# Decode attention of layer one moved into the first projection, start of both prompt attentions moved ahead, diagonals of the second made by ScalarE

## What was changed

- The projection of layer one makes all q tiles, then all k, then all v. From tile 10 on, each step also spreads one decode row of q over 128 partitions (two products with 8 contraction rows and 512 columns, against a one-hot tile). VectorE multiplies it with the cached keys, which now stay in rows, and sums per head (`dots`). The softmax lies between tiles 51 and 60, and from tile 61 on the cached values are the moving operand, 512 columns wide, with the probabilities of one decode row (16 heads) as weights (`values_a`).
- The new key and value enter as a fourth slot; the per-head blocks of the result are picked out by a mask and a sum on VectorE (`mix_a`), inside the prompt attention, and turned into `oT`.
- The scores of the first unit of each prompt attention are computed before the last tile of the projection ahead of it, and their softmax begins there.
- `diag_a` of VectorE becomes a scalar_tensor_tensor. The three diagonals of each unit in layer two are made by ScalarE, in its own order: exp of a unit, diagonals of the unit before, copy of its probabilities.
- The copies of shifted caches are spread otherwise: 24 in the first projection, 16 in one bunch at its end, 11 in the first MLP, 20 in one bunch ahead of the second, one per block behind it.

```diff
...
+        def a_slot(i):
+            return (cring[:, 0, 0:2 * D], cring[:, 1, 0:2 * D], cring[:, 1, 2 * D:4 * D])[i % NA]
+        def a_arrived(eng, i):
+            eng.wait_ge(a_landed[i % NA], 16 * (i // NA + 1))
+        def a_source(i):
+            if i < NK:
+                g, b0 = i // 4, 2 * (i % 4)
+                src = t[f"cache_a_win{g}"][0, b0:b0 + 2].rearrange("b (p r) a h d -> p r b a (h d)", r=DIL[g][1])
+                return src[:, 0, :, 0, :]
+            st, x, g = (i - NK) // 6, (i - NK) // 3 % 2, i % 3
+            src = t[f"cache_a_win{g}"][0, NJ * st:NJ * st + NJ].rearrange("b (p r) a h d -> p r b a (h d)", r=DIL[g][1])
+            return src[:, 0, :, 1, 512 * x:512 * x + 512]
...
-                if i >= 4 and shifts:
-                    d, s = shifts.pop(0)
+                if i < B_AOUT:
+                    n_copies = 1 if i >= 4 and i % 4 else 0
+                elif B_UP0 <= i < B_BIN:
+                    n_copies = 1 if i % 3 == 0 else 0
+                else:
+                    n_copies = {B_UP0 - 1: 16, B_UP1 - 1: 20}.get(i, 1 if i >= B_UP1 else 0)
+                for d, s in shifts[:n_copies]:
                     sp.dma_start(d, s).then_inc(S["copies_done"], 16)
+                del shifts[:n_copies]
...
+            def a_load(i):
+                if i == 1:
+                    pool.wait_ge(S["bias_done"], 10)
+                    pool.wait_ge(S["gains_turned"], 1)
+                    pool.wait_ge(S["tab_ready"], 5)
+                if NA <= i < NA + NK:
+                    pool.wait_ge(S["qa_read"], 2 * (i - NA) + 2)
+                elif i >= NA + NK:
+                    pool.wait_ge(S["pva_done"], i - NA - NK + 1)
+                src = a_source(i)
+                pool.dma_start(a_slot(i).rearrange("p (b n) -> p b n", b=src.shape[1]), src).then_inc(a_landed[i % NA], 16)
...
-            for u in range(2 * H):
-                pool.wait_ge(S["rc_ready"], u + 1)
-                if u >= 2:
-                    pool.wait_ge(S["probs_turned"], U0 + u - 1)
-                for k in range(3):
-                    ins = nc.gpsimd.tensor_scalar(diag_b[:, u % 2, k, :], ident[:, :], rc2[:, 3 * (u % 4) + k:3 * (u % 4) + k + 1], None, ALU.mult)
-                ins.then_inc(S["diag_ready"], 1)
...
-            r, held = 0, None
-            for blk in range(36):
-                pe.wait_ge(w_landed[blk % NW], 16 * (blk // NW + 1))
-                for half in range(2):
-                    i = 2 * blk + half
-                    tile(blk, half, E_AIN + i, hT).then_inc(S["gemm_done"], 1)
-                    if held is not None:
-                        pe.wait_ge(S["gemm_evac"], E_AIN + held[0] + 1)
-                        rows(r, held[1])
-                        r += 1
-                    g, kind, c = i // 24, i // 8 % 3, i % 8
-                    held = None if kind == 0 else (i, kT[:, g, c, :] if kind == 1 else vtmp[:, i % 2, :])
-            pe.wait_ge(S["gemm_evac"], E_AOUT)
-            rows(r, held[1])
+            def spread_q(n):
+                g, b = n // NB, n % NB
+                pe.wait_ge(S["oneh_ready"], 3)
+                pe.wait_ge(S["rows_evac"], DC * (g + 1))
+                if n >= 2:
+                    pe.wait_ge(S["qa_read"], n - 1)
+                for x in range(2):
+                    mm = pe.matmul(bk[4 + 2 * (n % 2) + x][:, :], oneh[32 * g:32 * g + NB, b, :], rowq[32 * g:32 * g + NB, 512 * x:512 * x + 512],
+                                   start=True, stop=True)
+                mm.then_inc(S["qbc_done"], 1)
+            def values_a(q):
+                st, x, g = q // 6, q // 3 % 2, q % 3
+                a_arrived(pe, NK + q)
+                for j in range(NJ):
+                    mm = pe.matmul(bk[4 + 2 * st + x][32 * j:32 * j + H, :], LA[:, NJ * st + j, g, :], a_slot(NK + q)[:, 512 * j:512 * j + 512],
+                                   start=(g == 0), stop=False)
+                mm.then_inc(S["pva_done"], 1)
...
+            held = None
+            for s in range(72):
+                blk, half = s // 2, s % 2
+                if half == 0:
+                    pe.wait_ge(w_landed[blk % NW], 16 * (blk // NW + 1))
+                if s == 71:
+                    pe.wait_ge(S["gemm_evac"], E_AIN + 71)
+                    score_a(0)
+                tile(blk, half, E_AIN + s, hT).then_inc(S["gemm_done"], 1)
+                if held is not None:
+                    pe.wait_ge(S["gemm_evac"], E_AIN + s)
+                    rows(s - 1, *held)
+                kind, g, c = s // 24, s // 8 % 3, s % 8
+                held = ((qT[:, g, c, :], kT[:, g, c, :], vtmp[:, s % 2, :])[kind], kind > 0)
+                if 10 <= s < 10 + NG * NB:
+                    spread_q(s - 10)
+                if s == 53:
+                    pe.wait_ge(S["smax_in"], 1)
+                    pe.transpose(bk[7][:, 0:P], mxa, ident[:, :]).then_inc(S["smax_turned"], 1)
+                if s == 55:
+                    pe.wait_ge(S["smax_diag"], 1)
+                    pe.matmul(bk[7][:, P:2 * P], ones[:, :], diag, start=True, stop=True).then_inc(S["smax_bc"], 1)
+                if s == 59:
+                    pe.wait_ge(S["smax_sum"], 1)
+                    pe.matmul(bk[7][:, 2 * P:3 * P], ones[:, :], mxa, start=True, stop=True).then_inc(S["smax_den"], 1)
+                if s >= 61:
+                    pe.wait_ge(S["pa_ready"], 1)
+                    values_a(s - 61)
+            values_a(11)
+            pe.wait_ge(S["gemm_evac"], E_AOUT)
+            rows(71, *held)
...
+            pe.wait_ge(S["rows_evac"], 72)
+            for i in range(2 * NS):
+                st, x = i // 2, i % 2
+                for j in range(NJ):
+                    mm = pe.matmul(bk[4 + i][32 * j:32 * j + H, :], LA[0:64 + NB, NJ * st + j, 3, :], rowv[0:64 + NB, 512 * x:512 * x + 512],
+                                   start=False, stop=True)
+            mm.then_inc(S["pnew_done"], 1)
...
-            pe.wait_ge(S["o_evac"], 2 * H)
-            pe.wait_ge(S["qbd_ready"], 2)
-            for g in range(NG):
-                for c in range(DC):
-                    mm = pe.matmul(bk[6][0:NB, (g * DC + c) * 16:(g * DC + c + 1) * 16], kT[:, g, c, SEQ:R], qbd[:, g, :, c, :],
-                                   start=True, stop=True)
-            mm.then_inc(S["newlog_done"], 1)
-            turn(0)
-            for n in range(n_sel0):
-                if n + 1 < n_sel0:
-                    turn(n + 1)
-                it, _, (g, x) = groups[n]
-                b, sq = it[1], squares(n)
-                if g == 0 and x == 0 and b >= 2:
-                    pe.wait_ge(S["qk_read"], b - 1)
-                for i in range(4):
-                    c = 4 * x + i
-                    mm = pe.matmul(bk[4 + b % 2][:, g * H + 2 * c:g * H + 2 * c + 2], sq[:, i * P:(i + 1) * P], qbd[:, g, b, c, :],
-                                   start=True, stop=True)
-                mm.then_inc(S["sq_used"], 1)
...
-            softmax(0)
-            pe.wait_ge(S["newlog_read"], 1)
-            for b in range(NB):
-                arrived(pe, ("av", b))
-                src = slot_of(("av", b))
-                for c in range(DC):
-                    for g in range(NG):
-                        mm = pe.matmul(bk[6][:, (b * DC + c) * 2:(b * DC + c) * 2 + 2], src[:, g * D + c * P:g * D + (c + 1) * P],
-                                       LA[:, b, g, 2 * c:2 * c + 2], start=(g == 0), stop=(g == NG - 1))
-                mm.then_inc(S["pva_done"], 1)
...
+                    if p == 19:
+                        pe.wait_ge(S["kcp_ready"], 1)
+                    if p == 20:
+                        pe.wait_ge(S["gates_ready"], 1)
+                        pe.wait_ge(S["gemm_evac"], E_BIN + 19)
+                        score_b(0)
+                        score_b(1)
+                    tile(blk, half, E_BIN + p, hT, P if j != 6 else 48, p % 2 if p < 19 else 26 - p).then_inc(S["gemm_done"], 1 if j != 6 else 2)
...
+            def dots(n):
+                g, b = n // NB, n % NB
+                dve.wait_ge(S["qbc_done"], n + 1)
+                a_arrived(dve, n // 2)
+                k, scr = a_slot(n // 2)[:, (n % 2) * D:(n % 2 + 1) * D], scrs[n % 2]
+                if n >= 2:
+                    dve.wait_ge(S["qa_read"], n - 1)
+                dve.tensor_tensor(scr[:, 0:512], bk[4 + 2 * (n % 2)][:, :], k[:, 0:512], ALU.mult)
+                link(dve.tensor_tensor(scr[:, 512:D], bk[5 + 2 * (n % 2)][:, :], k[:, 512:D], ALU.mult))
+                dve.tensor_reduce(LA[:, b, g, :], scr.rearrange("p (h d) -> p h d", h=H), AX.X, ALU.add).then_inc(S["qa_read"], 1)
+            def logits_new():
+                scr = scrs[0]
+                dve.wait_ge(S["rows_evac"], 48)
+                dve.wait_ge(S["qa_read"], NG * NB)
+                link(dve.tensor_tensor(scr, rowq, rowk, ALU.mult))
+                link(dve.tensor_reduce(newdot, scr.rearrange("p (h d) -> p h d", h=H), AX.X, ALU.add))
```

(193 more changed lines are left out.)

315 lines of the change are left out of this document (88 added, 227 removed).

## What the kernel has to compute

```python
def dilated_group(q, k, v, q_idx, window, dil, table):
    n_keys = window // dil + 1                       # 129 in each of the three groups
    offs = dil * jnp.arange(n_keys)
    kg, vg = k[:, q_idx[:, None] - offs], v[:, q_idx[:, None] - offs]
    logits = einsum('bqhd,bqjhd->bqhj', q, kg) * ATTN_SCALE + bias
    e = exp(logits - m); s = sum(e)
    return einsum('bqhj,bqjhd->bqhd', e / s, vg), m + log(s)

def mixer_a_sample(h, bufs, w_in, w_out, table):     # 8 decode rows; caches of 128, 512 and 2048 rows
    qkv = (h @ w_in).reshape(bsz, nt, 3, 3, N_HEADS, HEAD_DIM)
    for g in range(3):
        kv_all = concatenate([bufs[g], qkv[:, :, g, 1:3]], axis=1)
        o, l = dilated_group(qkv[:, :, g, 0], kv_all[:, :, 0], kv_all[:, :, 1], ...)
        new_bufs.append(kv_all[:, -keep:])           # the whole cache, moved by one row, is an output
    return merge_by_denominator(outs, lses) @ w_out, new_bufs
```

## The kernel as it stood

| | |
|---|---|
| three runs, median (lowest to highest) | 2035.99 us (2030.45 to 2064.47) |
| the profiled execution, its time / its span | 2037.03 us / 2035.3 us |
| mean granted TensorE clock | 0.863 |
| TensorE busy | 1829.5 us (90%), 9383 instructions |
| VectorE busy | 592.8 us (29%) |
| ScalarE busy | 373.0 us (18%) |
| GpSimd busy | 241.6 us (12%) |
| DMA, mean rate | 423.49 MB, 208 GB/s |

### Its profile

How to read it: one execution, slowest core, us unless ns; L and a number is a source line. 1 busy time by engine, 2 the same in 40 slices (tenths; PEclk the granted TensorE clock), 3 DMA queues, 4 the chain that set the end, 5 groups by cost and what they waited for, 6 DMA issues and landing times.

```text
span 2035.3 us, 25636 instructions
## 1 busy us (share of the span) xinstructions
PE 1829.5 (90%) x9383; PEld 1520.5 (75%) x9383; DVE 592.8 (29%) x1431; ACT 373.0 (18%) x1081; POOL 241.6 (12%) x378
## 2 busy tenths in 40 slices
PE   6999998999989998999999898999998654799997
PEld 5888787879989876777778687877765432588885
DVE  2111112782110131100367575323344430132101
ACT  1010101431100000000256464112242210000001
POOL 0100000230101010000010101012232324100000
PEclk8899999996555799999899899985578876899998
DMA  4799999201334799999999994870004547575441
GB/s 161 281 396 396 396 405 395 99 8 63 112 95 153 178 337 378 391 398 384 316 175 127 120 129 98 328 306 1 1 1 125 159 162 237 188 288 206 145 144 42
DMA packets 181455, 423.49 MB, mean 208 GB/s; under 512 B 12680, under 2 KB 150224, under 8 KB 178528
## 3 DMA queue, kind: packets, MB, share of 16 engines
q1 hardware_dynamic: 157056, 344.26, 50.3%
q0 software_dynamic: 20592, 67.47, 13.8%
q10 hardware_dynamic: 3696, 10.32, 1.3%
HBM read 413.87 MB, written 192.48 MB: 298 GB/s over the span
## 4 chain that ended last, share of the span: by engine, by line
PE 70%; DMA 14%; SPq 4%; DVE 4%; issue 4%; POOLq 2%; POOL 1%; ACT 1%; ACTq 0%; DVEq 0%
PE bank L588 17%; PE bank L740 8%; PE bank L753 7%; PE bank L632 5%; PE bank L714 4%; PE bank L667 4%; PE bank L693 3%; DMA wring<-mlp_w_up 3%; DMA area<-cache_b_kv 3%; DMA wring<-mlp_w_down 3%; DMA cring<-cache_b_kv 2%; SPq L466 2%; DMA wring<-a_w_in 2%; PE bank L895 2%; PE bank L881 2%
## 5 line engine op out<-in xcount | busy, mean ns | idle before, releaser
L588 PE MATMUL bank<-hT,wring 128*128 128x264 f32 (+1 forms) x1488 | 348.4, 391 | 2.6 <-DMA wring<-a_w_in 2.0
L588 PEld LDWEIGHTS bank<-hT,wring 128*128 128x128 f32 (+1 forms) x1488 | 280.8, 192 | 52.3 <-DMA wring<-a_w_in 2.9
L740 PE MATMUL bank<-hT,wring 128*128 128x264 f32 x1024 | 232.3, 389 | 15.0 <-DMA wring<-mlp_w_up 14.3
L753 PE MATMUL bank<-area,wring 128*128 128x264 f32 x1024 | 232.1, 388 | 11.4 <-DMA wring<-mlp_w_down 8.5
L740 PEld LDWEIGHTS bank<-hT,wring 128*128 128x128 f32 x1024 | 195.0, 191 | 51.9 <-issue 10.9
L753 PEld LDWEIGHTS bank<-area,wring 128*128 128x128 f32 x1024 | 193.2, 190 | 50.3 <-DMA wring<-mlp_w_down 10.5
L1549 ACT ACTIVATE turned<-xT 128x264 f32<-128x264 f32 x40 | 16.9, 423 | 692.9 <-DVE xT L1247 483.6
L667 PE MATMUL bank<-ident,cring 128*128 128x128 f32 x512 | 104.0, 356 | 31.4 <-DMA cring<-cache_b_kv 15.3
L667 PEld LDWEIGHTS bank<-ident,cring 128*128 128x128 f32 x512 | 83.5, 197 | 46.8 <-issue 24.7
L632 PE MATMUL bank<-hT,turned 128*128 128x128 f32 (+1 forms) x496 | 96.3, 347 | 13.1 <-DVE hT L1125 7.9
L632 PEld LDWEIGHTS bank<-hT,turned 128*128 128x128 f32 (+1 forms) x496 | 72.3, 222 | 42.8 <-issue 41.2
(11 more groups left out here) (290 smaller groups left out, 2302.0 us busy)
## 6 DMA issues: line engine op xcount, KB each, us to landing
a_win_sample<-cache_a_win SPq DMA_DIRECT2D x64, 2047.0 KB, 19.2
wring<-a_w_in SPq DMA_DIRECT2D x36, 1024.0 KB, 15.6
wring<-mlp_w_up SPq DMA_DIRECT2D x32, 1024.0 KB, 7.7
wring<-mlp_w_down SPq DMA_DIRECT2D x32, 1024.0 KB, 9.5
a_win_sample<-cache_a_win SPq DMA_DIRECT2D x16, 2044.0 KB, 17.5
cring<-cache_a_win POOLq DMA_DIRECT2D x48, 512.0 KB, 5.8
cring<-cache_b_kv SPq DMA_DIRECT2D x128, 128.0 KB, 3.0
cring<-cache_b_kv POOLq DMA_DIRECT2D x128, 128.0 KB, 3.2
```

The source lines that it names most:

```text
L588: mm = pe.matmul(bk[half if bank is None else bank][0:width, 0:R], wring[:, blk % NW, c, half * P:half * P + width], rhs[:, c, :], start=( ...
L740: mm = pe.matmul(bk[half][:, 0:R], wring[:, blk % NW, c, half * P:(half + 1) * P], hT[:, c, :], start=(c == 0), stop=(c == DC - 1))
L753: mm = pe.matmul(bk[half][:, 0:R], wring[:, blk % NW, c, half * P:(half + 1) * P], upT[:, f * R:(f + 1) * R], start=(f == 0), stop=(f == F ...
```

## Expected

TensorE was taken to bound every stage the change touches; 2036 - 212 (decode attention) - 3 (output projection) + 63 (projection) - 5 (layer-one attention) - 25 (first MLP) - 8 (layer two) = 1846 us, range 1802 to 1892.

## On the chip

Run time went down by 5.6%.

The changed kernel takes 1909.02 us (median of 10 runs, 1891.57 to 1919.93) where the kernel before takes 2032.68 us (10 runs, 2007.54 to 2064.53): ratio 0.9439, interval 0.9385 to 0.9492. The direction held; the median lies 63 us above the forecast and 17 us above the range. The profiled execution has a span of 1918.1 us.

What follows compares the result with a forecast made beforehand.

Steps and rivals of the forecast that it cites:

- The decode attention leaves 212 us, 63 come back in the projection: Layer one: the decode attention standing alone leaves the path, about 212 us; the first projection grows by 63 us.
- 24 spreads of q: First projection: the 48 products that spread q add 41 us on TensorE.
- Value products: First projection: 48 and 16 new value products in four column strips overlap and add 15 to 20 us.
- small turns of q: First projection: small turns of q add 5 us.
- the 8-row products leave the clock at 1.00: Projection and attention: strongest slower case was 8-row products holding clock 0.50, time near 2180 us; slower had chance 0.02.
- The prompt attention of layer one starts earlier and gets 5 us shorter: Layer one: earlier start 4 us, lost diagonal stall about 8, mask and sum on VectorE give back 7; 5 in the sum.
- The stall with the 6.76 us diagonal goes, 8 us: Prompt attention of layer one: it loses the stall with that VectorE diagonal, about 8 us.
- The first MLP gains 25 us, the output projection 3: First MLP loses its DMA stall with two thirds of its copies gone, 25 us; output projection's lower starting clock goes, 3.
- ScalarE's diagonals cost at most 20 us or win 35; 8 to the good in all with the earlier start: Layer two's attention: wins 35 us if the clock stays high, else loses up to 20; counted as 8 in all.
- GpSimd's diagonals bind nothing at clock 0.50: Layer two: TensorE is full at clock 0.50, so GpSimd's 0.60 us diagonals bind nothing there.
- The earlier start of that attention saves 5 us: Layer two: starting the prompt attention earlier saves 5 us, part of the 8 counted in all.

## Afterwards

### Why the sum was 63 us short

The kernel became faster, 2032.68 to 1909.02 us (in a second set on one chip 2000.39 to 1904.86; the kernel before spreads more, with its clock), chiefly because the decode attention of layer one no longer stands alone: its 212 us left the path, and in its place the projection, bound by TensorE, grew by 66 us (286 to 352 us in the two chains, from its first tile to the scores behind its last). The other gain is 30 us in the output projection and first MLP, whose weights no longer wait behind cache copies; it appears wherever the new copy schedule is used (270.2 us in the changed kernel, 270.6 in the kernel before with that schedule alone) and goes when the old one is put back (301.8). What is missing to the forecast comes from two steps: row stores of layer one stuck beside the bunch of copies, which the forecast left out (30 us less when the bunch waits for them), and ScalarE's diagonals, which it counted as nearly neutral (48 us less when GpSimd makes them again).

- *The decode attention leaves 212 us, 63 come back in the projection.* Right, and in its parts: TensorE is busy 344 us of the stage against 278. 24 spreads of q at 1.91 us are 46 us (41 forecast). Value products, 12 groups at 0.98 us and 3.6 us for the new value, are 15 us (15 to 20 forecast; the last 3.6 lie behind the projection). The rest is small turns of q and 0.2 us more in each tile that follows such products (3.76 against 3.56 us). Four column strips do overlap, since one product of 512 columns would by the spread cost 0.95 us and four cost 0.98. Also right was that the 8-row products leave the clock at 1.00.
- *The prompt attention of layer one starts earlier and gets 5 us shorter.* Wrong by 43 us in the profile: it took 163 us against 125. The forecast said nothing of the row stores, that is, of the new keys and values that go out to HBM. SyncE issues 16 copies of 2 MB within 10 us from 406.1 on, ScalarE issues the last two of these stores, 1 MB and 32 KB, at 409.0 and 409.4, and VectorE waits for all stores before it writes the attention's first output, which goes over a buffer that some of them read. Otherwise such a store is on the chain for 8 to 15 us; here it took 46.9, VectorE waited 35.1 us and TensorE 33.3. The wait of VectorE is there in all four profiles in which the bunch goes off at the end of the projection (33.4 to 36.6 us, once with the kernel before and the new schedule of copies alone) and in none of the others. With nothing changed but the bunch sent off after these stores, the output projection began 29.4 us earlier and the kernel took 1879.08 us. The Trainium skill, "DMA: Bandwidth & Descriptors", section "Queues, rings and completion order", says that each DMA engine takes turns between the queues it has work for, and that a completion increment lands only after every earlier write of that engine, whichever queue it came from. The trace agrees with both together: between 400 and 460 us SyncE's queue moved 18.70 MB and ScalarE's, with the stores, 1.08, so they were neither starved until 33 MB were through nor done in their own time. It can't tell the two rules apart.
- *The stall with the 6.76 us diagonal goes, 8 us.* Wrong: it is 6.77 us in the changed kernel too, and the mean of the 32 diagonals is 1244 ns against 1179. I had taken the other form of instruction for a way past GpSimd. In the changed kernel the diagonal takes 0.35 us with GpSimd idle, 1.9 beside its 1.81 us addition, and 6.77 beside its 8.84 us one, ending as it ends (552.5 and 552.4 us). The Trainium skill, "SBUF — State Buffer", section "SBUF: two separate sides", says that VectorE takes a port pair shared with GpSimd not only in its two-port modes but, against a GpSimd instruction that reads SBUF, also when it has two inputs in SBUF, and that the loser waits for the whole instruction. The new form has two such inputs (the identity twice), and the trace agrees.
- *The first MLP gains 25 us, the output projection 3.* Right: 30 together.
- *ScalarE's diagonals cost at most 20 us or win 35; 8 to the good in all with the earlier start.* Wrong. The forecast was 35 us won if the clock stays high and 20 lost if not, and the step that failed weighed these two as if the clock fell by chance, whoever makes the diagonals. That GpSimd's diagonals bind nothing at clock 0.50 was true, with 6.2 us per unit in either kernel. But the diagonals decide whether the full clock can last. With ScalarE making them, copies, exps and diagonals follow one another on one engine; at 1.00 two units take 8.3 us where TensorE's own work is shorter. In three of the four profiles with ScalarE's diagonals the clock rose 13 times in this stage and fell again 11 times, 3 to 11 us after the rise, and the last thing before each fall was a wait of TensorE of 2.2 to 3.2 us for this chain. With GpSimd making them two units take 7.0 us, TensorE is busy 19.7 of 20 us, and in all four profiles the clock rose once and stayed to the last turn. The first rise comes as late with either: after 44, 64 and 107 us, or not before the last turn, with ScalarE's diagonals, after some 20, 33, 88 and 133 us with GpSimd's. So when it comes is chance as far as these runs show, and whether it lasts is not. In the profile of the changed kernel behind the account above it is the latter, so the 25 us by which its stage is longer than in the kernel before are mostly that chance; the profiles of the other runs show the mechanism. In the profiles the stage took 190.5, 174.7, 180.0 and 177.6 us with ScalarE's diagonals and 165.5, 116.6, 122.7 and 146.0 with GpSimd's. That the whole isn't luck either is seen in the mean clocks: 0.886 to 0.910 in the 24 executions of the changed kernel and its variants with ScalarE's diagonals, 0.915 to 0.940 in the 10 with GpSimd's. With this part alone undone the kernel took 1861.16 us, 48 less than changed. The copies are no rival for this: the DMA moves 216 GB/s in this stage in the changed kernel's profile and 3 with one copy per block, where the clock went up and down all the same.
- *The earlier start of that attention saves 5 us.* Wrong: 97.0 us from the first tile of the projection to the first turn, 96.7 before. The last tile now runs after the first scores, and maximum, exp and diagonals still come behind it; TensorE waits 3.1 us for ScalarE's diagonals there.

With both misses undone, the stores let through and the diagonals back on GpSimd, the kernel took 1822.85 us, 82 us less than the changed kernel on the same chip (1904.86). What stays open is what ends the low clock. Moving GpSimd's 8.84 us addition out of the attention was not tried.

### What to carry to other kernels

Before big copies are put in one bunch into a quiet stretch of the DMA, look for the small transfers that something waits for just behind it, and let those go first. When a helper's work is moved to another engine because the matmul engine hides it, count that engine's whole chain from turn to turn at the full clock, not at the clock of the profile: if it is longer than TensorE's own work, the idle time can bring the clock down again each time that it has risen, and the cost is far more than the helper's own time. Work whose products are narrow is cheap to hide in a large projection once its data is the moving operand.

### What the runs showed of the hardware that was not expected

- A 128x128 scalar_tensor_tensor of VectorE took 0.35 us alone and as long as GpSimd's operation beside it lasted, up to 6.77 us.
- Products with 8 contraction rows and 512 columns, a third of TensorE's time between 98 and 239 us, left the granted clock at 1.00.
- TensorE at clock 0.50 with no idle time at all (177.00 of 177 us from 1225 us on) stayed there in the attention of layer two, in which it works with 64-row and 128-row products of 15 to 256 columns; in other profiles the clock rose after 20 to 133 us of the same work.
- At clock 1.00 in the same work, waits of 2.2 to 3.2 us came just before each of 11 falls to 0.50; with no wait of TensorE on record (80.99 of 82 us busy) it stayed at 1.00.
- Of two stores, 1 MB and 32 KB, issued 3 us behind the first of 16 copies of 2 MB, the second was complete 47 us later, against 8 to 15 us on the chain otherwise.
